# Three token blocks pass the first FFN in turn, with other stages in the same ticks

## The diff under test

Everything from the first norm to the scan becomes a `Task`, with one generator per engine; each `yield` ends a tick. Tasks run in windows: a front list and a behind list advance side by side, tick by tick, and each engine has the front's part of a tick ahead of the behind part. The token blocks are now 512, 386 and 384 columns (context, own and one other chunk; three others; three others), and each passes the FFN with all its weights loaded and split anew. The scan is cut in groups of 4, 4 and 5 slots, each with its own projection and inputs. The projected columns, keys and values are stored to DRAM and read back. The FFN has PSUM banks 0 to 2 and the other stages 3 to 7. The scan has no filler matmuls; it turns its operands in two parts and uses half-array products where it had masked ones. The own columns are projected in the last projection. The code of the last stage, the rows of the own tokens, keeps its steps.

```diff
-BLOCKS = [(0, BANK, 0), (BANK, BANK, 0), (SEQ, CTX, 1)]
+GROUPS = [(0, S_OT), (S_OT, S_OT + 4), (S_OT + 4, SLOTS)]
+FF_BANKS = 3
+TOKENS = [TokenBlock(0, 0, 512, 512, [(0, CTX, 1), (CTX, BANK - CTX, 0)], [0]),
+          TokenBlock(1, 512, 386, 384, [(0, 386, 0)], [1, 2, 3]),
+          TokenBlock(2, 896, 384, 384, [(0, 384, 0)], [4, 5, 6])]
...
+    def paced(self, program):
+        n = 0
+        for _ in program:
+            n += 1
+            yield
+        assert n <= self.length, (type(self).__name__, n, self.length)
+        for _ in range(self.length - n):
+            yield
...
+def side_by_side(behind, front):
+    for _ in zip_longest(chain(*front), chain(*behind)):
+        pass
...
+class Ffn(Task):
+    length = 6 * 2 * FF_ROUNDS + 4 * FF_ROUNDS
...
+    def bank(self, q):
+        return self.k.ps[:, (self.q0 + q) % FF_BANKS, 0:self.block.tn]
...
+        def inner(g, f):
+            for half, name in enumerate(("gate", "up")):
+                q = FF_ORDER.index((name, 2 * g + f))
+                n = self.p0 + ffn_piece(g, 4 * f + half)
+                bank_free(q)
+                pe.wait_ge(sem["ffn_lo"], n + 1)
+                for kt in range(KT):
+                    mm = three(pe, self.bank(q), whi[:, n % FF_RING, kt], wlo[:, n % FF_RING, kt], self.hi[:, kt],
+                               self.lo[:, kt], kt == 0, kt == KT - 1)
+                    if kt in (2, 5):
+                        yield
+                mm.then_inc(sem[f"{name}_ready"], 1)
+                yield
...
-                for p, i, s in now:
-                    if 0 < s - LEVEL0 < LEVELS:
-                        keep_busy(level_bank(p, s - LEVEL0), 4)
...
+            windows = [([first[0]], [FfnStart(k, weights, late)]),
+                       ([first[1]], [ffn[0]]),
+                       ([second[0], kept_own, project[0], inputs[0], scans[0], first[2]], [ffn[1]]),
+                       ([second[1], project[1], inputs[1], scans[1]], [ffn[2]]),
+                       ([second[2], project[2]], []),
+                       ([inputs[2], scans[2], Finish(k, scans[2])], [attention])]
...
+                @block.tensor
+                def _(pe):
+                    for behind, front in windows:
+                        side_by_side([t.paced(t.pe(pe)) for t in behind], [t.paced(t.pe(pe)) for t in front])
```

More of the change, by code:

```diff
@@ L143, in block, with pe, act, dve @@
         return self.enter_context(self.nc.Block())
[L146 to L161, removed]
+class Task:
+    length = 0
+    def pe(self, pe):
+        return iter(())
+    def act(self, act):
+        return iter(())
+    def dve(self, dve):
+        return iter(())
+    def pool(self, pool):
+        return iter(())
+    def sp(self, sp):
+        return iter(())
+    def paced(self, program):
[9 more added lines that the diff above has]
+        pass
+def idle(n):
+    for _ in range(n):
+        yield
 def three(pe, out, whi, wlo, ahi, alo, start, stop):
@@ L215, in _ @@
         def _(pool):
+            pool.memset(k.ones[:], 1.0 / D)
             pool.memset(k.ident[:], 0.0).then_inc(pool_done, 1)
@@ L633, in columns, with __init__ @@
[L633 to L655 removed]
+class TokenBlock:
+    def __init__(self, n, first, tn, kept, segs, others):
+        self.n, self.first, self.tn, self.kept, self.segs, self.others = n, first, tn, kept, segs, others
@@ new lines, with ffn_piece @@
+FF_ROUNDS = FT // 2
+FF_YS = KT * FF_ROUNDS
+FF_PIECES = 3 * FT
+FF_RAW, FF_RING = 3, 4
+FF_UNITS = 2 * FT + FF_YS
+def ffn_piece(g, j):
+    if g == 0:
+        return (0, 1, None, None, 2, 3)[j]
+    if g == FF_ROUNDS:
+        return 4 + 6 * (g - 1) + j - 2
+    return 4 + 6 * (g - 1) + j
+FF_SOURCE = {}
+for _g in range(FF_ROUNDS + 1):
+    for _j, _from in enumerate((6 * _g, 6 * _g + 1, 6 * _g - 2, 6 * _g - 1, 6 * _g + 2, 6 * _g + 3)):
+        if (_j in (2, 3)) and _g or _j not in (2, 3) and _g < FF_ROUNDS:
+            FF_SOURCE[ffn_piece(_g, _j)] = _from
@@ new lines, with ffn_split_at @@
+assert sorted(FF_SOURCE.values()) == list(range(FF_PIECES))
+def ffn_split_at(g, label):
+    last = g == FF_ROUNDS
+    out = []
+    if label == "u0.0":
+        out.append(ffn_piece(g, 4))
+    if label == "y.1" and 0 < g < FF_ROUNDS or label == "g1.0" and g == 0:
+        out.append(ffn_piece(g, 5))
+    if label in ("g1.0", "g1.2") and g + 1 < FF_ROUNDS:
+        out.append(ffn_piece(g + 1, 0 if label == "g1.0" else 1))
+    if label == "u1.0":
+        out.append(ffn_piece(g + 1, 2))
+        if g + 1 == FF_ROUNDS:
+            out.append(ffn_piece(g + 1, 3))
+    if label == "g0.0" and g:
+        out.append(ffn_piece(g, 3))
+    if last and label in ("y.1", "y.2"):
+        out.append(FF_PIECES + (0 if label == "y.1" else 1))
+    return out
@@ new lines, with ada_at, ffn_labels @@
+ADA_LABELS = ("g0.2", "u0.1", "u0.2", "g1.2", "u1.1", "u1.2")
+def ada_at(g, label):
+    if label in ADA_LABELS:
+        m = len(ADA_LABELS) * g + ADA_LABELS.index(label)
+        return m if m < LATE else None
+    return None
+def ffn_labels():
+    for g in range(FF_ROUNDS + 1):
+        if g < FF_ROUNDS:
+            for label in ("g0.0", "g0.1", "g0.2", "u0.0", "u0.1", "u0.2"):
+                yield g, label
+        if g:
+            for label in ("y.0", "y.1", "y.2", "y.3"):
+                yield g, label
+        if g < FF_ROUNDS:
+            for label in ("g1.0", "g1.1", "g1.2", "u1.0", "u1.1", "u1.2"):
+                yield g, label
@@ new lines, with __init__, sp, act @@
+class FfnStart(Task):
+    length = 3
+    def __init__(self, k, weights, ada):
+        self.k, self.weights, self.ada = k, weights, ada
+    def sp(self, sp):
+        k = self.k
+        for n in range(FF_RAW):
+            self.weights.load(sp, n)
+        load_x(sp, k, 1)
+        for v in range(2):
+            sp.dma_start(self.ada.c_row[:, v], k.d_c_rows[v]).then_inc(k.sem["c_loaded"], 16)
+        for m in range(2):
+            sp.dma_start(self.ada.w[:, m], k.d_ada[m]).then_inc(k.ada_loaded[m], 16)
+        yield
+        for n in range(2):
+            self.weights.load(sp, FF_RAW + n)
+        yield
+    def act(self, act):
+        k = self.k
+        yield
+        for n in range(2):
+            self.weights.split_hi(act, n)
+        act.wait_ge(k.sem["c_loaded"], 32)
+        act.activation(self.ada.c_row[:], self.ada.c_row[:], ACT.Silu).then_inc(k.sem["c_ready"], 1)
+        yield
+    def dve(self, dve):
+        yield
+        for n in range(2):
+            self.weights.split_lo(dve, n)
+        yield
@@ new lines, with __init__, tile_of, load @@
+class LateModulation:
+    def __init__(self, k):
+        place = Place(k.nc, "late", ADA_AT, NORM1_AT)
+        self.k = k
+        self.c_row = place.sb("c_row", [P, 2, D])
+        self.w = place.sb("w", [P, 2, D])
+    def tile_of(self, m):
+        return m if m < BOTH else m - BOTH
+    def load(self, sp, m):
+        if 2 <= m < LATE:
+            sp.wait_ge(self.k.sem["ada_step"], m - 1)
+            sp.dma_start(self.w[:, m % 2], self.k.d_ada[self.tile_of(m)]).then_inc(self.k.ada_loaded[m % 2], 16)
+    def product(self, dve, m):
+        k = self.k
+        v = int(m < BOTH)
+        at = M_EARLY * KT + self.tile_of(m)
+        if m == 0:
+            dve.wait_ge(k.sem["c_ready"], 1)
+        dve.wait_ge(k.ada_loaded[m % 2], 16 * (m // 2 + 1))
+        dve.tensor_tensor_reduce(out=self.w[:, m % 2], in0=self.w[:, m % 2], in1=self.c_row[:, v], scale=1.0, scalar=0.0,
+                                 op0=ALU.mult, op1=ALU.add, accum_out=k.mod[:, at, v:v + 1]).then_inc(k.sem["ada_step"], 1)
+    def finish(self, dve):
+        k = self.k
+        b0, (m0, m1, m2) = PAR["b_ada"][0], [m * KT for m in (M_EARLY, M_ROWS, NMOD)]
+        dve.wait_ge(k.sem["ada_step"], LATE)
+        for v, end in enumerate((m2, m1)):
+            dve.tensor_tensor(k.mod[:, m0:end, v], k.mod[:, m0:end, v], k.par[:, b0 + m0:b0 + end], ALU.add).then_inc(
+                k.sem["ada_step"], 1)
+        dve.wait_ge(k.sem["ada_step"], LATE + 2)
+        for v in range(2):
+            gain(dve, k, 1, v, "norm_mix", 4).then_inc(k.sem["ada_step"], 1)
@@ new lines, with __init__, pe, act @@
+class KeepOwn(Task):
+    length = 4
+    ROWS = (NMOD - M_ROWS) * KT
+    def __init__(self, k, norm):
+        self.k, self.norm = k, norm
+        place = Place(k.nc, "keep", KEEP_AT, PROJ1_AT)
+        self.x_tok = place.sb("x_tok", [P, D])
+        self.mod_rows = place.sb("mod_rows", [self.ROWS, P])
+    def pe(self, pe):
+        k, sem = self.k, self.k.sem
+        pe.wait_ge(sem["norm_lo"], KT * (self.norm + 1))
+        for kt in range(KT):
+            pe.transpose(k.ps[:, 4 + kt // 4, (kt % 4) * P:(kt % 4 + 1) * P], k.x[0][:, kt, OWN0:OTH0], k.ident[:])
+        pe.transpose(k.ps[0:self.ROWS, 6, 0:P], k.mod[:, M_ROWS * KT:NMOD * KT, 0], k.ident[:]).then_inc(
+            sem["own_turned"], 1)
+        yield
+    def act(self, act):
+        k, sem = self.k, self.k.sem
+        yield
```

(148 more changed lines are left out.)

2861 lines of the change are left out of this document (1497 added, 1364 removed).

## The computation

```python
x  = x  + 0.5 * mod_x[2] * swiglu(modulated_norm(x,  norm_ffn1, mod_x, 0), wg1, wu1, wd1)
xc = xc + 0.5 * mod_c[2] * swiglu(modulated_norm(xc, norm_ffn1, mod_c, 0), wg1, wu1, wd1)
px = modulated_norm(x,  norm_mix, mod_x, 3) @ w_in
pc = modulated_norm(xc, norm_mix, mod_c, 3) @ w_in
o_na = na_attention(qx, kx, vx, kc, vc, rpb)              # window of the grid, and all context keys
feats = rwkv_prep(token_shift(p[..., OFF_RW:OFF_GATE], mu0, mu1), ...)
s_cf, s_cb, _ = rwkv_bidir(feats_c, 0, 0, ...)            # context first, then the latents, both directions
_, _, y = rwkv_bidir(feats_x, s_cf, s_cb, True)
o_rw = rwkv_out(y, feats_x, ...)
x = x + mod_x[5] * merge_branches(px, o_na, o_rw, ...)
x = x + 0.5 * mod_x[8] * swiglu(modulated_norm(x, norm_ffn2, mod_x, 6), wg2, wu2, wd2)
return rmsnorm(x, norm_final)
# 1024 latent tokens, 256 context tokens, D = 1024, D_FF = 2816, 8 heads of 64 for attention and 8 for RWKV-7
```

## Baseline

| | |
|---|---|
| median time | 2353.84 us |
| the profiled execution, slowest core | 2354.1 us |
| spans of the 8 cores | 2338.2 to 2354.1 us |
| TensorE busy | 1975.3 us (84%) |
| VectorE busy | 1089.4 us (46%) |
| ScalarE busy | 631.7 us (27%) |
| GpSimd busy | 233.3 us (10%) |
| read from HBM | 169.10 MB |
| mean granted TensorE clock of the eight cores | 0.920 to 0.924 |

### One profiled run, no edit

The page is one execution under the profiler, slowest core; times in us unless marked ns, Lnnn a source line. Parts: engine busy times, 40 slices in busy tenths (PEclk is TensorE's granted clock), DMA queues, the critical chain, the costliest instruction groups (busy, mean ns, idle before and its releaser), DMA issues. The chain is left out here.

```text
span 2354.1 us, 29973 instructions; the slowest of 8 cores (2338.2 to 2354.1 us)
## 1 busy us (share of the span) xinstructions
PE 1975.3 (84%) x12669; PEld 1631.7 (69%) x12669; DVE 1089.4 (46%) x1789; ACT 631.7 (27%) x976; POOL 233.3 (10%) x188
## 2 busy tenths in 40 slices
PE   6579999999999999995789699863488888975787
PEld 3258888888888888882676588741388888863565
DVE  0444434435443443446111256458644555443675
ACT  0431111111111111116122321254333333323464
POOL 3310000000000000004000000004333332101000
PEclk9779999999999999997899899876699999997799
DMA  7231312221231132110111311200000000009782
GB/s 235 91 98 55 108 37 81 90 81 63 72 107 55 54 107 72 54 36 27 63 45 45 108 63 48 105 0 0 1 2 2 2 2 6 2 1 309 267 296 110
DMA packets 40291, 176.56 MB, mean 75 GB/s; under 512 B 6080, under 2 KB 8928, under 8 KB 32608
## 3 DMA queue, kind: packets, MB, share of 16 engines
q1 hardware_dynamic: 40160, 174.66, 21.9%
HBM read 169.10 MB, written 5.54 MB: 74 GB/s over the span
## 5 line engine op out<-in xcount | busy, mean ns | idle before, releaser
L166 PE MATMUL ffn_ps<-h_lo,ffn_w_hi 128*128 128x512 f32 (+1 forms) x1056 | 374.6, 355 | 14.2 <-DVE ffn_w_lo L538 14.2
L167 PE MATMUL ffn_ps<-h_hi,ffn_w_lo 128*128 128x512 f32 (+1 forms) x1056 | 374.5, 355 | 0.0
L168 PE MATMUL ffn_ps<-h_hi,ffn_w_hi 128*128 128x512 f32 (+1 forms) x1056 | 374.2, 354 | 0.0
L166 PEld LDWEIGHTS ffn_ps<-h_lo,ffn_w_hi 128*128 128x128 f32 x1056 | 200.3, 190 | 42.7 <-DVE ffn_w_lo L538 14.9
L167 PEld LDWEIGHTS ffn_ps<-h_hi,ffn_w_lo 128*128 128x128 f32 x1056 | 200.3, 190 | 27.6
L168 PEld LDWEIGHTS ffn_ps<-h_hi,ffn_w_hi 128*128 128x128 f32 x1056 | 200.1, 189 | 27.9
L595 DVE SCALAR_TENSOR_TENSOR first<-ffn_ps,gate,first 128x512 f32<-128x512 f32 (+1 forms) x264 | 170.6, 660 | 92.4 <-PE ffn_ps L168 92.4
L582 DVE TENSOR_TENSOR ffn_a_whole<-ffn_a_whole,ffn_ps 128x512 f32<-128x512 f32 (+1 forms) x66 | 39.5, 599 | 370.7 <-PE ffn_ps L168 370.7
L166 PE MATMUL ffn_ps<-ffn_a_lo,ffn_w_hi 128*128 128x512 f32 (+1 forms) x528 | 187.9, 356 | 5.8 <-DVE first L595 5.8
L167 PE MATMUL ffn_ps<-ffn_a_hi,ffn_w_lo 128*128 128x512 f32 (+1 forms) x528 | 187.0, 354 | 0.0
L168 PE MATMUL ffn_ps<-ffn_a_hi,ffn_w_hi 128*128 128x512 f32 (+1 forms) x528 | 186.8, 354 | 0.0
(11 more groups left out here) (387 smaller groups left out, 3959.1 us busy)
## 6 DMA issues: line engine op xcount, KB each, us to landing
ffn_raw<-in_w_ffn_dram SPq DMA_DIRECT2D x66, 512.0 KB, 4.8
first<-in_w_gu_dram SPq DMA_DIRECT2D x17, 1024.0 KB, 6.5
ffn_ada_w<-in_w_ada_late_dram SPq DMA_DIRECT2D x32, 512.0 KB, 3.9
row<-in_w_ada_late_dram SPq DMA_DIRECT2D x32, 512.0 KB, 4.0
ada_ada_w<-in_w_ada_dram SPq DMA_DIRECT2D x6, 2048.0 KB, 10.1
projection_raw<-in_w_rw_dram SPq DMA_DIRECT2D x15, 512.0 KB, 4.6
first<-in_w_gate_dram SPq DMA_DIRECT2D x6, 1024.0 KB, 20.0
first<-in_w_down_dram SPq DMA_DIRECT2D x6, 1024.0 KB, 6.0
```

What stands on the lines that cost most here:

```text
L166: pe.matmul(out, whi, alo, start=start, stop=False)
L167: pe.matmul(out, wlo, ahi, start=False, stop=False)
L168: return pe.matmul(out, whi, ahi, start=False, stop=stop)
```

## On the chip

The kernel now needs 2.4% more time.

The kernel after the change takes 2,407 us (median of its three undisturbed runs, 2,404.7 to 2,423.2; a fourth run was disturbed, one die at a lower clock) against 2,354 us. The ratio is 1.0242, 95% interval 1.0197 to 1.0287. The prediction was 2,130 us.

What follows compares the result with a forecast made beforehand. TensorE was taken to be bound by its stream in the FFN. Gains of 70 + 65 + 30 + 25 + 70 + 60 less 95 made 225 us, so 2,354 becomes about 2,130 us, range 2,040 to 2,235.

Steps and rivals of the forecast that it cites:

- Hiding stages beside the FFN, and attention beside the last group: Before the own rows: gains of 65 us (inputs), 30 (norms' waits at start), 25 (second norms), 60 (attention), 70 (scan filler gone).
- What the cut costs: 95 us charged for extra splits, three FFN banks, tied ticks, longer VectorE holds, block 2's first norm and projections through memory.
- The FFN's 70 us: FFN: weights bound 256-column matmuls at 153 ns; new blocks take 846 us instead of some 918, gaining 70.
- The filler's 70 us: Scan: 1,352 filler matmuls, at least 53 ns each, go; some 70 us, mostly real since the FFN fills the gaps.
- The threefold splits: FFN weights: 132 more splits at about 1.15 us, 150 us more on VectorE, which stays under its time.
- The inputs beside the FFN: Scan inputs: TensorE idles 36 and 74 us; for eight of thirteen slots they move beside the FFN, gaining 65 us.
- The first norm of block 2: Behind the FFN: this norm stands out instead of being hidden, costing 25 us within the 95 charged.
- The way to the other side: Some 350 two-part ticks: TensorE waits about 0.8 us each for VectorE or ScalarE, 280 us, giving 2,410; slower 0.06.

## Review

### Why the prediction was wrong

The main cause, shown: to run beside the FFN, the stages between the first norm and the end of the scan were cut into pieces by token block and rewritten, and these cut stages cost 290 us more than the whole ones before anything is put beside FFN blocks 1 and 2 (the second and third token block). With nothing beside these blocks the cut kernel took 2,645 us against 2,354 (ratio 1.1228, 1.1194 to 1.1262). Running stages beside the FFN then gave 232 us back, and the 57 us that are left are the loss. Attention beside the last group's work, already in both of these kernels, is worth 79 us more: with the attention put last the changed kernel took 2,488 us. So 311 us were earned against some 368 us of cost (57 + 311; this sum is worked out, such a kernel was not run). Which part of the rewriting costs how much is known by stage and, but for the filler matmuls and VectorE's extra splits, not by single edits.

Point by point:

- Hiding stages beside the FFN, and attention beside the last group. I had counted 65 + 30 + 25 us for inputs and norms, 60 for attention, and 70 for a scan without filler whose gaps the FFN fills, 250 in all. Measured: 232 + 79 = 311 us. The mechanism was right and the size was too small. It is measured against the slow new stages, though: attention alone takes about 125 us in the new kernel, where it took 77 before, so there was more to hide.
- What the cut costs. I had charged 95 us in all, and it was 290 us with attention already beside the last group's work, 368 us by the sum above. This is the step that failed. By stretches, the cut kernel with nothing beside blocks 1 and 2 spends 107 us more on the scan and its closing (540 against 433), 83 more on inputs with attention (317 against 234, although attention is beside them there), 85 more on norms and projections (466 against 381) and 24 more up to the end of the FFN. The inputs are the largest piece: with the attention out of its way the last group's scan started 31 us sooner, so the three inputs by themselves take about 66 + 98 + 122 = 286 us, where the inputs of all thirteen slots took 157.
- Of this cost, the scan. The three scans take 511 us where the whole one took 388, 123 more; the closing takes 16 less. Two things stand behind the 123. By the code each group pays 9 ticks for the lag of the second pair and 11 to drain, 92 + 92 + 110 = 294 ticks, where the whole scan has 118 steps of two halves, 236; and each group prepares its tables anew (the copy of 5.4 us for which TensorE waits before the scan's first product). But a slot is slower too while both pairs run, where neither lag nor drain is in the way. The second pair's writes of `sc_a_t`, one for each slot, stand 31.2 us apart per slot before (1687.3 to 2061.7 us, twelve slots) and 35.8 to 36.4 us in the three groups (754.4 to 861.9 and 1440.8 to 1549.9 us, three slots each, and 2203.8 to 2349.0 us, four), for the same 18 half steps or ticks. Thirteen slots at 5 us are some 65 of the 123 us, which leaves some 60 for the lags, the draining and the preparations. Why a slot is slower stays open: the pairs stand half a slot apart instead of one step, the operands are turned in two parts, and no run changed one of these alone; the filler matmuls are not it, as told below.
- Of this cost, the other stages. Here the split into store and reload, shorter operands and repeated chains was only argued: no run undid one of them alone. The trace shows one such piece: ScalarE waits 11.3 us, until 1257 us, for the projected columns to come back from memory, and TensorE, out of work at 1250.6 us, stands until 1265.9 us.
- The FFN's 70 us. I had inferred 153 ns for a matmul of 256 columns from 213 ns for one of 512, the columns at 2.4 GHz. The timeline of the kernel before has 227 ns and 120 ns from start to start:

```profile
599.83 0.39 PE L167 MATMUL ffn_ps<-h_hi,ffn_w_lo 128*128 128x512 f32 x1
600.05 0.39 PE L168 MATMUL ffn_ps<-h_hi,ffn_w_hi 128*128 128x512 f32 x1
...
607.83 0.28 PE L166 MATMUL ffn_ps<-h_lo,ffn_w_hi 128*128 128x256 f32 x1
607.95 0.28 PE L167 MATMUL ffn_ps<-h_hi,ffn_w_lo 128*128 128x256 f32 x1
```

Every matmul costs about 13 ns on top of its columns, the small block is not bound by its weights, and 1,584 x (227 + 227 + 120) ns are 909 us before. After it is 227, 176 and about 174 ns, 914 us. The gain is zero. In the stretches the FFN even lost: alone, or beside the first norm only, its three blocks take 385 + 293 + 288 = 966 us, where it took 920 before. The Trainium skill, page "TensorE: Matmul & The Clock Gate", section "Back-to-back issue gap", puts the isolated gap at the columns over 2.4 GHz plus 2.5 ns, 216 ns for 512; the trace shows 11 ns more, with a weight load ahead of each matmul, and the measurement decides.
- The filler's 70 us. I took 1,352 filler matmuls as time that would be freed. With them removed from the kernel before and nothing else changed, that kernel became 57 us slower (ratio 1.0241), its scan at a granted clock near 0.7 instead of 0.97. They stood in gaps and held the clock. Their loss is not what makes the changed kernel slow, though: put back there at both half steps, in all groups with nothing beside blocks 1 and 2, they raised the clock from 0.68 to 0.97 and the kernel gained about 7 us of 2,645.
- The threefold splits. Charged inside the 95 us, and right in kind: with seven eighths of the low split left out for blocks 1 and 2 (128 us of VectorE) the kernel was 30 us faster, about half of it in the stretches where the inputs already fill VectorE.
- The inputs beside the FFN. I had read TensorE's 110 idle us between 1480 and 1720 us as the inputs', though these stand from 1515 to 1672 us (TensorE idle 88 of 157), and expected them to be filled for eight slots of thirteen. With the FFN held in the inputs of the first two groups the kernel was only some 25 us slower, where 85 us of FFN matmuls stood in them. VectorE is busy 70 of 86 and 87 of 124 us there, the FFN needs VectorE for its splits and sums, and TensorE's queue then stops for 25.8 us at the scan's first product with FFN work behind it. Where the 232 us were earned is estimated from the stretches, with the FFN's matmuls in them at 176 ns each: beside FFN blocks 1 and 2 the two scans took 213 + 209 us with 127 + 126 us of FFN in them, and alone 160 + 154, a gain of 145; the inputs 86 + 124 us with 85 in them against 66 + 98 alone, a gain of 39 (the run with the FFN held there says some 25); norms and projections 222 + 162 us with 91 + 72 in them against 169 + 117, a gain of 65. The first norm of block 2, which stands out behind FFN block 1 as I had foreseen, takes some 15 back.
- The way to the other side that I had named gave 2,410 us by 0.8 us of waiting in each of 350 ticks. The time fits by luck and the mechanism does not: in the scans beside the FFN TensorE is busy 96% of the time, and its waits come in a few long pieces (from 492 to 1625 us, 50.5 us in two waits for the first product of a scan, 18.8 us in four and 16.4 us in one wait of the FFN).

### What to carry to other kernels

Before pricing what an overlap hides, price the kernel that the overlap needs, run in series: fill and drain of every pipeline that is cut, every chain of short steps that now runs three times, every operand that is now loaded or split again. One run with the front work held tells this at once. Filler work that looks free to remove should be removed alone first, and its worth is not carried from one form of a loop to another. And when two programs share in-order engines, look for the first instruction of a stage that waits for the whole stage before it, since the other program's work is caught behind it.

### What the runs showed of the hardware that I had not expected

- What the granted clock is worth depends on the form of the loop. In the first group of the cut scan 0.68 against 0.97 changed the time from the first to the last use of `sc_a_t` from 120.5 to 117.4 us, 3%, and the whole kernel by about 7 us. In the scan before, about 0.70 against 0.97 changed it from 420.9 to 377.5 us, 10%, and the whole kernel by 57 us.
- VectorE and GpSimd slow each other. The sum of the scan's product and the identity, two SBUF operands of 128x512, took 692 ns before and 1,396 ns after; GpSimd's subtraction, started beside it, took 1,774 ns before and 1,281 ns after. Which one is lengthened changed with the order. In the kernel after, GpSimd starts 0.3 to 0.4 us ahead and VectorE is long in all 26 uses. In the kernel before, VectorE starts 0.04 to 0.05 us ahead in 25 of 26 uses, and GpSimd is long in these; in the one where GpSimd started 2.1 us later it took 1,267 ns. After, then before:

```profile
L1812 DVE TENSOR_TENSOR sc_a_t<-sc_alpha_beta,kept_ident x26: 1381/1396/1552, 804.2 to 2108.7; 128x512 f16<-128x512 f32 x26
...
L1720 POOL TENSOR_TENSOR sc_system<-kept_ident,sc_alpha_beta x26: 1262/1281/1299, 803.9 to 2108.2; 128x512 f32<-128x512 f32 x26
```

```profile
L1534 DVE TENSOR_TENSOR sc_a_t<-sc_alpha_beta,ident x26: 691/692/694, 1684.2 to 2061.7; 128x512 f16<-128x512 f32 x26
...
L1448 POOL TENSOR_TENSOR sc_one_less_alpha_beta<-ident,sc_alpha_beta x26: 1267/1774/1782, 1684.3 to 2061.7; 128x512 f32<-128x512 f32 x26
```

The columns are the shortest, median and longest duration in ns. The Trainium skill, page "SBUF — State Buffer", section "SBUF: two separate sides", says that VectorE with two SBUF inputs and GpSimd contend for one pair of ports that is held for a whole instruction. The trace agrees: the one that starts later is the longer one, by some 490 ns on GpSimd and 700 ns on VectorE.
- In the kernel after, TensorE's granted clock was 0.50, the lower level of 1.2 GHz, from 1750 to 1775 us with TensorE busy 25 of 25 us by the trace, in the projection of 128 and 130 columns (119 matmuls, one every 210 ns); it had been 1.00 from 1675 to 1700 us, in matmuls of 384 columns. The kernel before has 0.50 from 1525 to 1550 us, with TensorE busy 16 of 25 us, in matmuls most of which have 2 columns. Why the clock is low in these places was not tested.
